# Gate and up products 512 columns wide, issued ahead of the previous expert's down product, in a mixture-of-experts decoder step

## The chip, the cores and the metric

One Trainium2 chip, one core of it. The metric is device time in microseconds of one execution; before the change it is 2191.42 us, the median of three runs (2187.80 to 2191.56).

## The reference, cut to what matters

Two layers of a decoder run over 1032 tokens (1024 prompt tokens and 8 sample tokens), all in float32. A layer is a mixer (input projection, sliding-window attention and a gated convolution, output projection, layer norm) and then a hierarchical mixture of experts. The change touches the experts alone:

```
def hier_moe(x, ...):                      # x: 1032 tokens x 1024
    grp    = argmax of 4 group probabilities
    top_i  = the 2 best of the group's 8 experts     # 32 experts in all
    gate   = p(group) * renormalised p(expert)
    for each expert e, over the tokens that chose it:
        h = silu(x @ w_gate[e]) * (x @ w_up[e])      # 1024 x 512 each
        y[token] += gate * (h @ w_down[e])           # 512 x 1024
```

w_gate, w_up and w_down of one expert are 2 MiB each. Every layer reads all 32 experts, 192 MiB.

## The kernel before, in words

The kernel has one program per engine: SyncE (SP) issues the weight transfers, TensorE (PE) multiplies and turns, ScalarE (ACT) and VectorE (DVE) evict, GpSimd (POOL) issues gathers and scatters of rows. They are tied by semaphores, and each engine works strictly in the order written for it.

The 32 experts of a layer are sorted by how many tokens chose them, and get a fixed place e in the order. A place has one of three sizes: 96 rows (MID), 64 rows (HALF) or 128 rows (P, in the code `rows == P`). Places 0 and 1 are MID; then MID and HALF alternate; places 14 and 15 are P. A HALF expert uses half of PE's columns for gate and the other half for up at the same time, so that two matmuls run side by side; a MID expert does that for its first 64 rows, and its last 32 rows ("the quarter", L853 to L858) go as four side by side, each 256 columns wide. Every float32 matmul stands as two instructions in the trace.

For each expert e the kernel has these steps:

- POOL gathers the rows (`gather`, L1916) and later adds the results to the token array in DRAM (`scatter`, L1933). Both are indirect transfers. A scatter waits until the one before it has landed.
- PE turns the gathered rows (`gathered`, L845) into banks 0 and 1; ACT (L1159) and DVE (L1640) evict them.
- PE makes the gate and up products (`gate_up`, L849). For MID and HALF the 512 hidden columns are cut into two halves q of 256 each, bank 2 + q; a half is 8 accumulating steps of a gate matmul (L876) and an up matmul (L878). For P they are L872.
- ACT takes silu of each half (L1176; the quarter's L1167), DVE multiplies by up and the token's gate (L1660; L1649).
- PE turns the gated values (`hidden_turned`, L884; L891 for the quarter, L900), one half into bank 4 and one into bank 5; ACT evicts bank 4 (L1184, L1187), DVE bank 5 (L1669).
- PE makes the down products (`down`, L904): L921 and L923 are 512 wide and side by side, L928 is the quarter (bank 5), L915 the P form. ACT (L1198, L1201) and DVE (L1677) evict.

The order on PE (`pair`, L933) is gate_up(e), the first half of hidden_turned(e), gathered(e+1), the second half, down(e). For the last six experts (from `TAIL` = 26, L967 to L985) it is already gate_up(e), gathered(e+1), down(e-1), hidden_turned(e).

The weights have three buffers for gate and up and two for down. SP issues them in this order, each behind the release of the buffer it writes (L476 to L479):

```
for n in range(3, NE):
    gate_up_in(n, n % 3, ranked_expert(n))             # waits for gate_up(n - 3)
    down_in(n - 1, (n - 1) % 2, ranked_expert(n - 1))  # waits for down(n - 3)
```

All go into one hardware queue over 16 DMA engines. Before a product PE waits for its weights (L863, L864, L907).

Of the kernel before, what the change touches and what calls it, by code (L numbers as in the profile page):

```python
# [15 lines left out]
P = 128  # L16
DM = 1024
KD = DM // P
# [22 lines left out]
TAIL = NE - 6  # L41
# [5 lines left out]
EARLY_PAIRS = 6  # L47
NBLK = NE + OVER
# [51 lines left out]
def build(nc, a):  # L100

    ctx = ExitStack()
    with ctx:
# [96 lines left out]
        def ws(off, *shape, parts=P):  # L200
# [53 lines left out]
        hid_by_row = hid.rearrange("t (q f j) -> t q j f", q=2, j=2)  # L254
# [26 lines left out]
            "xg_a", "xg_d", "gu_mm", "silu", "h_ready", "dn_mm", "y_a", "y_d", "sc_out0", "sc_out1", "gq_mm", "silu_q", "hq_ready", "y_q", "ht_mm", "ht_a", "ht_d",  # L281
# [18 lines left out]
                "l2_sum", "l2_mean", "l2_square", "act_ev", "silu_q", "y_q", "ht_a", "ot_ev", "ot_half", "ov_silu", "ov_xa", "p_ready", "pt_ev", "rk_exp", "silu",  # L300
# [18 lines left out]
        def _(sp):  # L319
# [37 lines left out]
            for l in range(DEPTH):  # L357
# [104 lines left out]
                def ranked_expert(n):  # L462
                    pair = n // 2
                    if pair == EARLY_PAIRS + 1:
                        col = FIRST + n % 2
                    else:
                        col = (FULL, WIDE)[n % 2] + pair - (1 if pair <= EARLY_PAIRS else 2)
# [55 lines left out]
        def _(pe):  # L523
# [5 lines left out]
            pe.sem_inc(s["gu_mm"], 6)  # L529
# [5 lines left out]
            for l in range(DEPTH):  # L535
# [301 lines left out]
                def gathered(e, slot, turn, rows):  # L837
                    n = NE * l + e
                    pe.wait_ge(s[f"xg_in{slot}"], 16 * (NE // 2 * l + turn + 1))
# [9 lines left out]
                def gate_up(e, slot, slot3, turn3, rows, m):  # L849
                    def quarter():  # L850
                        pe.wait_ge(s["ht_d"], BASE + n)
                        pe.wait_ge(s["y_q"], BASE + NMID * l + m - 1)
                        pe.wait_ge(s["hq_ready"], BASE + NMID * l + m - 1)  # L853
                        for k in range(KD):
                            for t, (w, q) in enumerate(((wu_half, 0), (wu_half, 1), (wg_half, 0), (wg_half, 1))):
                                last = mm(ps[QUART * t:QUART * (t + 1), 5, 0:256], xgT[:, slot, k, HALF:MID],  # L856
                                          w[slot3][q][:, k], start=(k == 0), stop=(k == KD - 1))
                        last.then_inc(s["gq_mm"], 1)  # L858

                    n = NE * l + e  # L860
                    pe.wait_ge(s["xg_a"], BASE + n + 1)
                    pe.wait_ge(s["xg_d"], BASE + n + 1)
                    pe.wait_ge(s[f"wg_in{slot3}"], BASE + 16 * (TURNS3[slot3] * l + turn3 + 1))  # L863
                    pe.wait_ge(s[f"wu_in{slot3}"], BASE + 16 * (TURNS3[slot3] * l + turn3 + 1))  # L864
                    if rows == MID and e <= TAIL:
                        quarter()
                    pe.wait_ge(s["h_ready"], BASE + 2 * n)
                    for q in range(2):
                        if rows == P:
                            for w, at_c in ((wg_half, 0), (wu_half, 256)):  # L870
                                for k in range(KD):
                                    last = mm(ps[:, 2 + q, at_c:at_c + 256], xgT[:, slot, k], w[slot3][q][:, k],  # L872
                                              start=(k == 0), stop=(k == KD - 1))
                        else:
                            for k in range(KD):
                                mm(ps[HALF:P, 2 + q, 0:256], xgT[:, slot, k, 0:HALF], wg_half[slot3][q][:, k],  # L876
                                   start=(k == 0), stop=(k == KD - 1))
                                last = mm(ps[0:HALF, 2 + q, 0:256], xgT[:, slot, k, 0:HALF], wu_half[slot3][q][:, k],  # L878
                                          start=(k == 0), stop=(k == KD - 1))
                        last.then_inc(s["gu_mm"], 1)  # L880
                    if rows == MID and e > TAIL:
                        quarter()

                def hidden_turned(e, q, rows, m):  # L884
                    n = NE * l + e
                    pe.wait_ge(s["ht_a" if q == 0 else "ht_d"], BASE + n)
                    if rows == MID and q == 0:
                        pe.wait_ge(s["hq_ready"], BASE + NMID * l + m)
                        settle(pe, s["pe_passed"])
                        for f in range(2):  # L890
                            tr(ps[:, 4, 256 + f * HALF:256 + (f + 1) * HALF], hidq_by_row[:, f],  # L891
                               ident[0:HALF, 0:HALF])
                    if q == 1:
                        pe.wait_ge(s["y_q"], BASE + NMID * l + (m - 1 if rows == MID else m))
                    pe.wait_ge(s["h_ready"], BASE + 2 * n + q + 1)
                    live = min(rows, HALF) if rows < P else P
                    if rows < P:
                        settle(pe, s["pe_passed"])
                    for f in range(2 * q, 2 * q + 2):
# [1223 lines left out]
```

## Time and profile before

| what | value |
|---|---|
| median of 3 runs | 2191.42 us |
| the profiled execution: span, first to last instruction | 2188.9 us |
| around the span (start and end of the execution), against the median | 2.5 us |
| PE busy | 2025.1 us, 93% |
| VectorE busy | 694.0 us, 32% |
| ScalarE busy | 407.8 us, 19% |
| moved by DMA | 527.49 MB, mean 241 GB/s |

Busy time is the time in which an engine has an instruction of the program running. The expert stage is about 497 to 1063 us in the first layer and 1576 to 2142 us in the second; mixer, routing and norms lie around them. The profile gives the time granted to PE's clock as a share of full speed, and the DMA share as the mean busy share of the 16 DMA engines. The profiled execution's own total time is not listed apart from the three runs; its span is 2.5 us under their median.

### The profile page before, as it was taken

What the parts mean: (1) busy time and instruction counts of PE and PEld (TensorE: products, weight loads), DVE (VectorE), ACT (ScalarE), POOL (GpSimd) and SP (SyncE); (2) the same over time, 40 slices, a digit from 0 to 9 for tenths busy, and PEclk for the clock granted to TensorE, in tenths of its full rate; (3) what the DMA queues carried; (4) which work ended last, traced back from release to release, by engine and by line L of the source; (5) the groups of instructions that cost most, each with busy time, mean ns of one, the idle gap of its engine ahead of it and who ended that gap; (6) DMA issues with size and microseconds to landing.
All of it is one profiled execution on the core that took longest, in us unless ns stands there. A gap on an engine that the chain in (4) does not pass through costs nothing.

```text
span 2188.9 us, 32420 instructions
## 1 busy us (share of the span) xinstructions
PE 2025.1 (93%) x12912; PEld 1206.5 (55%) x12912; DVE 694.0 (32%) x1352; ACT 407.8 (19%) x1048; POOL 295.5 (13%) x312
## 2 busy tenths in 40 slices
PE   8999999989998999999599999999999989998991
PEld 5666655555554664555366666555655446544550
DVE  4512166662111111111483122766611111111114
ACT  2011123301211111111110111233021111111113
POOL 1200011101111111111231000211011111111104
PEclk9999999999999999999799999999999989999996
DMA  6611012358999999999525010223699999999984
GB/s 224 190 33 35 20 41 101 122 218 330 358 375 383 400 371 379 375 370 364 215 85 158 29 39 10 77 83 136 248 360 371 381 385 381 372 383 371 370 330 165
DMA packets 75115, 527.49 MB, mean 241 GB/s; under 512 B 14298, under 2 KB 23386, under 8 KB 50034
## 3 DMA queue, kind: packets, MB, share of 16 engines
q1 hardware_dynamic: 62162, 491.52, 58.4%
q0 software_dynamic: 12800, 33.84, 6.3%
q8 instruction: 107, 1.75, 0.3%
q14 instruction: 46, 0.38, 0.1%
HBM read 485.69 MB, written 54.08 MB: 247 GB/s over the span
## 4 chain that ended last, share of the span: by engine, by line
PE 85%; DMA 5%; DVE 4%; issue 4%; ACT 1%; POOL 0%; SPq 0%; POOLq 0%; DVEq 0%
PE ps L574 19%; PE ps L876 18%; PE ps L921 9%; PE ps L714 9%; PE ps L856 5%; PE ps L555 4%; DMA arena<-in_w_up 3%; PE ps L845 3%; PE ps L872 3%; PE ps L928 3%; PE ps L900 2%; PE ps L915 1%; PE ps L758 1%; DMA ytok<-arena,gidx 1%; PE ps L661 1%
## 5 line engine op out<-in xcount | busy, mean ns | idle before, releaser
L876 PE MATMUL ps<-arena 128*64 128x256 f32 x1920 | 447.6, 389 | 5.6 <-DMA arena<-in_w_up 5.6
L878 PE MATMUL ps<-arena 128*64 128x256 f32 x1920 | 447.9, 389 | 0.0
L574 PE MATMUL ps<-arena 128*128 128x344 f32 x1440 | 421.1, 453 | 0.0
L574 PEld LDWEIGHTS ps<-arena 128*128 128x128 f32 x1440 | 272.0, 190 | 142.9 <-issue 3.6
L876 PEld LDWEIGHTS ps<-arena 128*64 128x64 f32 x1920 | 253.9, 135 | 174.9 <-issue 27.3
L921 PE MATMUL ps<-arena 128*64 128x512 f32 x480 | 243.9, 656 | 46.4 <-issue 45.8
L878 PEld LDWEIGHTS ps<-arena 128*64 128x64 f32 x1920 | 253.4, 134 | 0.0
L923 PE MATMUL ps<-arena 128*64 128x512 f32 x480 | 244.3, 656 | 0.0
L1933 POOL DMA_INDIRECT ytok<-arena,gidx x64 | 92.7, 1449 | 949.9 <-ACT arena L1201 404.4
L1660 DVE SCALAR_TENSOR_TENSOR arena<-ps,gates,arena 64x256 f32<-64x256 f32 (+1 forms) x128 | 61.0, 477 | 451.5 <-ACT arena L1176 451.5
L714 PE MATMUL ps<-arena 128*128 128x512 f32 x448 | 197.6, 599 | 5.0 <-ACT arena L1121 5.0
L921 PEld LDWEIGHTS ps<-arena 128*64 128x64 f32 x480 | 66.9, 150 | 166.8 <-issue 163.0
L1677 DVE COPY arena<-ps 64x512 f32<-64x512 f32 (+1 forms) x64 | 44.4, 693 | 329.7 <-PE ps L928 215.5
L714 PEld LDWEIGHTS ps<-arena 128*128 128x128 f32 x448 | 84.6, 191 | 108.5 <-issue 108.5
L856 PE MATMUL ps<-arena 128*32 128x256 f32 x2048 | 122.7, 389 | 8.6 <-ACT arena L1198 7.2
L1176 ACT ACTIVATE arena<-ps 64x256 f32<-64x256 f32 (+1 forms) x128 | 48.7, 381 | 418.1 <-PE ps L878 360.3
L1043 ACT COPY arena<-ps 128x344 f32<-128x344 f32 x90 | 40.0, 444 | 361.3 <-PE ps L574 324.4
L856 PEld LDWEIGHTS ps<-arena 128*32 128x32 f32 x2048 | 64.0, 108 | 72.9 <-issue 28.4
L555 PE MATMUL ps<-arena 128*128 128x344 f32 x288 | 88.9, 465 | 5.6 <-ACT arena L1049 5.6
L1198 ACT COPY arena<-ps 32x256 f32<-32x256 f32 x128 | 46.3, 362 | 231.3 <-PE ps L928 230.2
L1326 DVE SCALAR_TENSOR_TENSOR arena<-arena,sinT 32x344 f32<-32x344 f32 x120 | 75.6, 630 | 27.8 <-ACT arena L1043 16.5
L1067 ACT ACTIVATE arena<-arena,sm 128x256 f32<-128x256 f32 x128 | 63.4, 496 | 90.6 <-DVEq L1402 90.6
(251 smaller groups left out, 2055.4 us busy)
## 6 DMA issues: line engine op xcount, KB each, us to landing
arena<-in_w_gate SPq DMA_DIRECT2D x64, 2048.0 KB
arena<-in_w_up SPq DMA_DIRECT2D x64, 2048.0 KB
arena<-in_w_down SPq DMA_DIRECT2D x64, 2048.0 KB
arena<-in_w_in SPq DMA_DIRECT2D x36, 512.0 KB, 3.5
arena<-out_y_all SPq DMA_DIRECT2D x16, 512.0 KB, 3.7
xs<-arena SPq DMA_DIRECT2D x16, 512.0 KB, 2.6
ytok<-arena SPq DMA_DIRECT2D x16, 512.0 KB, 3.6
arena<-ytok SPq DMA_DIRECT2D x16, 512.0 KB, 7.3
```

Source lines behind the costliest of these rows:

```text
L555: last = mm(ps[:, c, 0:CH], wring[:, c, k * P:(k + 1) * P], xT[:, k, ch * CH:(ch + 1) * CH], start=(k == 0), stop=(k == KD - 1))
L574: last = mm(ps[:, 3 * half + ch, 0:CH], wring[:, slot, k * P:(k + 1) * P], xT[:, k, ch * CH:(ch + 1) * CH], start=(k == 0), stop=(k == KD ...
L714: last = mm(ps[0:rows, 6 + n, :], mix[:, k, 0:rows], wo[:, k, n * 512:(n + 1) * 512], start=(k == 0), stop=(k == KD - 1))
L845: last = tr(ps[:, k // 4, (k % 4) * P:(k % 4) * P + rows], xg_by_row[slot][0:rows, k], ident[0:rows, 0:rows])
L856: last = mm(ps[QUART * t:QUART * (t + 1), 5, 0:256], xgT[:, slot, k, HALF:MID], w[slot3][q][:, k], start=(k == 0), stop=(k == KD - 1))
L872: last = mm(ps[:, 2 + q, at_c:at_c + 256], xgT[:, slot, k], w[slot3][q][:, k], start=(k == 0), stop=(k == KD - 1))
L876: mm(ps[HALF:P, 2 + q, 0:256], xgT[:, slot, k, 0:HALF], wg_half[slot3][q][:, k], start=(k == 0), stop=(k == KD - 1))
L878: last = mm(ps[0:HALF, 2 + q, 0:256], xgT[:, slot, k, 0:HALF], wu_half[slot3][q][:, k], start=(k == 0), stop=(k == KD - 1))
L921: mm(ps[0:HALF, 6, :], hT[:, f, 0:HALF], wd[slot][:, f, 0:512], start=(f == 0), stop=(f == FD - 1))
L923: last = mm(ps[HALF:P, 7, :], hT[:, f, 0:HALF], wd[slot][:, f, 512:DM], start=(f == 0), stop=(f == FD - 1))
L1326: last = v.scalar_tensor_tensor(rot[to, i % 2], ztmp[of, r % 3, cols], 2.0 * (q % 2) - 1, sinT[of, cols], ALU.mult, ALU.mult)
L1933: g.indirect_dma_start(out=a["ytok"][0], out_offset=bass.IndirectOffsetOnAxis(ap=gidx[0:rows, col:col + 1], axis=0), in_=ys[0:rows, slot], ...
```

## The change

All experts take the order that the last six had. A table `kind(e)` replaces the separate loops. Gate and up are 512 columns wide: for MID and HALF both in bank 2 (gate in its upper 64 partitions, up in the lower), the quarter in bank 3; for P gate in bank 2 and up in bank 3. The gated values are computed by one instruction 512 wide, all turned into bank 4, and evicted by DVE alone. SP's gate and up transfer waits on one more semaphore, the turn of the next rows. On POOL the gather of e+3 stands ahead of the scatter of e.

```diff
 def gate_up_in(n, slot, e):
-    sp.wait_ge(s["gu_mm"], BASE + 2 * (NE * l + n) + 2)
+    sp.wait_ge(s["gu_mm"], BASE + NE * l + n + 1)
+    sp.wait_ge(s["xg_mm"], BASE + NE * l + n + 1)
...
 # PE, gate_up, MID and HALF
-    for q in range(2):
-        for k in range(KD):
-            mm(ps[HALF:P, 2 + q, 0:256], xgT[:, slot, k, 0:HALF], wg_half[slot3][q][:, k], ...)
-            last = mm(ps[0:HALF, 2 + q, 0:256], xgT[:, slot, k, 0:HALF], wu_half[slot3][q][:, k], ...)
-        last.then_inc(s["gu_mm"], 1)
+    for k in range(KD):
+        mm(ps[HALF:P, 2, :], xgT[:, slot, k, 0:HALF], wg[slot3][:, k], ...)
+        last = mm(ps[0:HALF, 2, :], xgT[:, slot, k, 0:HALF], wu[slot3][:, k], ...)
+    last.then_inc(s["gu_mm"], 1)
+    # then, for MID, the quarter as before, into bank 3
...
 # PE, hidden_turned: one pass of all values
-    pe.wait_ge(s["ht_a" if q == 0 else "ht_d"], BASE + n)
-    if q == 1:
-        pe.wait_ge(s["y_q"], BASE + NMID * l + (m - 1 if rows == MID else m))
-    for f in range(2 * q, 2 * q + 2):
-        last = tr(ps[:, 4 + q, (f % 2) * P:(f % 2) * P + live], hid_by_row[0:live, q, f % 2], ...)
+    pe.wait_ge(s["ht_d"], BASE + n)
+    pe.wait_ge(s["h_ready"], BASE + n + 1)
+    for f in range(FD):
+        last = tr(ps[:, 4, f * live:(f + 1) * live], hid_by_row[0:live, f], ident[0:live, 0:live])
...
 # PE, the order of all experts
+    gathered(0)
+    for e in range(NE):
+        gate_up(e)
+        if e < NE - 1:
+            gathered(e + 1)
+        if e > 0:
+            down(e - 1)
+        hidden_turned(e)
+    down(NE - 1)
...
 # DVE evicts all turned values
+    last = v.tensor_copy(hT[:, :, 0:live], ps[:, 4, 0:4 * live].rearrange("p (f t) -> p f t", f=4))
+    if rows == MID:
+        last = v.tensor_copy(hT.rearrange("p (q f) t -> p f q t", q=2)[:, :, :, HALF:MID],
+                             ps[:, 4, 256:384].rearrange("p (f q t) -> p f q t", f=2, q=2))
+    last.then_inc(s["ht_d"], 1)
...
 # POOL
+    gather(0); gather(1); (ranked_ready); gather(2)
+    for e in range(NE):
+        if e < NE - 3:
+            gather(e + 3)
+        scatter(e)
```

ACT and DVE follow PE's order: silu or gating of e, rows of e+1, results of e-1, and on DVE then the turned values of e.

## Rows read from the trace of the kernel before

**Rows 1.** The page, part 4: the chain of waits, shares of the span by engine.
```profile
PE 85%; DMA 5%; DVE 4%; issue 4%; ACT 1%; POOL 0%; SPq 0%; POOLq 0%; DVEq 0%
```

**Rows 2.** By stretch: busy us (instructions) of each engine, granted clock, DMA share, GB/s.
```profile
553.00:1045.00 492.00, 463.37 (x3853) 262.80 (x3854) 74.79 (x155) 84.28 (x219) 66.44 (x55) 0.97 0.99 376
1632.00:2125.00 493.00, 465.19 (x3846) 262.50 (x3846) 73.86 (x154) 83.35 (x217) 65.90 (x54) 0.96 0.99 374
520.00:525.00 5.00, 5.00 (x76) 3.08 (x70) 0.48 (x1) 0.38 (x1) 2.51 (x2) 1.00 1.03 436
```

**Rows 3.** Waits (total us, times, longest), then the chain (start, us, what).
```profile
PE ps L921 <- issue: 45.8, 15, 5.0
...
681.76 4.75 issue
686.52 1.08 PE ps L921
687.64 0.81 PE ps L921
```

**Rows 4.** The chain of waits through experts 4 and 5.
```profile
571.30 3.76 PE ps L856 x64
...
582.47 0.38 PE ps L891 x2
...
585.21 0.42 PE ps L921
...
587.79 1.86 PE ps L928 x32
...
597.43 1.09 PE ps L845 x8
...
602.49 3.76 PE ps L856 x64
```

**Rows 5.** Timeline of PE (start, us, instruction, [idle before, releaser]).
```profile
540.02 3.84 PE L856 MATMUL ps<-arena 128*32 128x256 f32 x64 [1.80 <-ACT arena L1198]
...
1009.88 0.41 PE L876 MATMUL ps<-arena 128*64 128x256 f32 x1 [0.85 <-DMA arena<-in_w_up]
...
1026.90 0.41 PE L876 MATMUL ps<-arena 128*64 128x256 f32 x1 [0.98 <-DMA arena<-in_w_up]
...
1044.85 0.41 PE L876 MATMUL ps<-arena 128*64 128x256 f32 x1 [1.24 <-DMA arena<-in_w_up]
```

**Rows 6.** Groups by line and shape on DVE, 550 to 1000 us.
```profile
L1660 DVE SCALAR_TENSOR_TENSOR arena<-ps,gates,arena 64x256 f32<-64x256 f32 x48 | 22.9, 476 | 156.7 <-ACT arena L1176 156.7
L1677 DVE COPY arena<-ps 64x512 f32<-64x512 f32 x23 | 15.9, 693 | 122.2 <-PE ps L928 86.5 <-PE ps L923 35.8
...
L1669 DVE COPY arena<-ps 128x128 f32<-128x128 f32 x24 | 7.0, 292 | 21.4 <-PE ps L900 21.4
```

**Rows 7.** Timeline of the first expert's start on PE, and SP's transfers.
```profile
498.94 3.84 PE L856 MATMUL ps<-arena 128*32 128x256 f32 x64 [0.70 <-ACT arena L1159]
...
510.41 0.34 SPq L426 DMA_DIRECT2D arena<-in_w_gate  x1
...
530.95 0.34 SPq L426 DMA_DIRECT2D arena<-in_w_gate  x1
...
551.51 0.34 SPq L426 DMA_DIRECT2D arena<-in_w_gate  x1
```

**Rows 8.** By stretch, around the starts of both expert stages.
```profile
525.00:535.00 10.00, 10.00 (x78) 6.13 (x76) 1.71 (x4) 1.67 (x5) 0.00 (x0) 1.00 0.68 221
545.00:555.00 10.00, 10.00 (x80) 6.12 (x78) 1.87 (x5) 1.57 (x5) 0.00 (x0) 1.00 0.68 229
1605.00:1615.00 10.00, 10.00 (x73) 5.70 (x68) 1.71 (x4) 1.67 (x5) 0.00 (x0) 1.00 0.80 271
1625.00:1635.00 10.00, 10.00 (x76) 5.79 (x74) 1.58 (x4) 1.57 (x5) 0.00 (x0) 1.00 0.70 240
531.00:532.00 1.00, 1.00 (x9) 0.93 (x9) 0.48 (x1) 0.57 (x3) 0.00 (x0) 1.00 0.47 98
```

More of the change, by code:

```diff
@@ L47, with kind @@
 EARLY_PAIRS = 6
+RANKED = FIRST + 2 * EARLY_PAIRS
+def kind(e):
+    if e < FIRST:
+        return MID, e, e + 1
+    if e in (RANKED, RANKED + 1):
+        return P, FIRST + e - RANKED, 0
+    pair = (e - FIRST) // 2 - (1 if e > RANKED else 0)
+    return (HALF, WIDE + pair, 0) if e % 2 else (MID, FULL + pair, FIRST + pair + 1)
 NBLK = NE + OVER
@@ L881, in gate_up @@
[L881 to L885, printed above, removed]
-                    pe.wait_ge(s["ht_a" if q == 0 else "ht_d"], BASE + n)
-                    if rows == MID and q == 0:
+                    live = P if rows == P else HALF
+                    pe.wait_ge(s["ht_d"], BASE + n)
+                    pe.wait_ge(s["h_ready"], BASE + n + 1)
+                    if rows < P:
+                        settle(pe, s["pe_passed"])
@@ L948, in _ @@
-                gathered(0, 0, 0, MID)
-                def at_slots(e):
-                    return (e % 3, (e + 1) % 3), (e // 3, (e + 1) // 3)
-                def three_pairs(i, e0, m0):
-                    for j in range(0, 6, 2):
-                        slot3, turn3 = at_slots(e0 + j)
-                        pair(6 * i + e0 + j, 3 * i + (e0 + j) // 2, slot3, (2 * i + turn3[0], 2 * i + turn3[1]),
-                             3 * i + m0 + j // 2, MID, HALF, P)
-                pair(0, 0, *at_slots(0), 1, MID, MID, MID)
@@ L972, in products_out @@
-                def products_out(e):
-                    down(e, e % 2, e // 2, (MID, HALF)[e % 2])
-                def turned(e):
-                    hidden_turned(e, 0, (MID, HALF)[e % 2], e // 2 + 1)
-                    hidden_turned(e, 1, (MID, HALF)[e % 2], e // 2 + 1)
-                products_in(TAIL)
-                turned(TAIL)
-                for e in range(TAIL + 1, NE):
-                    products_in(e)
-                    products_out(e - 1)
-                    turned(e)
@@ L1160, in xg_evict @@
                                    ).then_inc(s["xg_a"], 1)
-                def silu(e, rows, turn=None):
-                    n = NE * l + e
-                    def quarter():
-                        act.wait_ge(s["gq_mm"], BASE + NMID * l + turn)
-                        act.wait_ge(s["hq_ready"], BASE + NMID * l + turn - 1)
-                        nc.scalar.activation(sgq, ps[HALF:P, 5, 0:256], ACT.Silu).then_inc(s["silu_q"], 1)
-                    if rows == MID and e <= TAIL:
-                        quarter()
-                    live = P if rows == P else HALF
-                    for q in range(2):
-                        act.wait_ge(s["gu_mm"], BASE + 2 * n + q + 1 + 6)
-                        act.wait_ge(s["h_ready"], BASE + 2 * n + q - 1)
-                        src = ps[:, 2 + q, 0:256] if rows == P else ps[HALF:P, 2 + q, 0:256]
-                        nc.scalar.activation(sg[0:live, q * 256:(q + 1) * 256], src, ACT.Silu).then_inc(s["silu"], 1)
-                    if rows == MID and e > TAIL:
-                        quarter()
@@ L1193, in y_evict @@
+                        nc.scalar.activation(sgq, ps[HALF:P, 3, 0:256], ACT.Silu).then_inc(s["silu_q"], 1)
+                def y_evict(e):
+                    rows, slot, n = kind(e)[0], e % 2, NE * l + e
                     live = P if rows == P else HALF
```

304 lines of the change are left out of this document (101 added, 203 removed).

## The prediction

> **What bounds the kernel now.** The page's chain of waits comes first, and it names the wrong suspect: 85% of the span is PE and 5% is DMA [rows 1]. A chain follows what ran, not what would have been waited for a moment later, so the next view is the busy time by stretch. From 553 to 1045 us, nearly the whole expert stage of the first layer, the DMA engines were 0.99 busy at 376 GB/s; the second layer has the same stretch at 0.99 and 374 [rows 2]. PE was busy 463 of the 492 us there. So the stage is limited by its weights: 6 MiB (6.29 MB) an expert, in three transfers of 2 MiB. Where weights alone move, the queues reach 436 GB/s, with the engines full as well [rows 2]; the gathers and scatters of rows take the difference.
>
> The detail agrees. PE waited 45.8 us, in 15 pieces, before a down product (L921), with "issue" as the cause [rows 3]. The evictions it needs were over, which leaves the w_down transfer. The pair of experts 4 and 5 ran without such a wait and took 31.2 us, 571.30 to 602.49 [rows 4], or 15.6 an expert. The down product of expert 10 started at 686.52, when its weights were in; the last gate-up product, expert 31, started at 1044.85 and waited for w_up [rows 3, 5]. Between the two the queue delivered g12 to g31 and d11 to d29 (g is the 4 MiB of w_gate and w_up, d the 2 MiB of w_down): 59 transfers of 2 MiB, 19.7 experts, in 358 us, 18.2 us an expert. PE needs 15.6, the loads 18.2. Time in this stage is the landing of the last w_up, plus what follows it.
>
> **The change, part by part.** (1) Products 512 wide. In a MID or HALF expert, 32 steps of 256 columns took 7.4 us, from the quarter's end at 571.30 + 3.76 = 575.06 to 582.47; a 512-wide step (L921) takes 0.42 us [rows 4], so 16 steps with their start take 6.9: 0.5 us less an expert. A 128-row expert has 64 steps now and 32 then, about 1 us less by the same two paces. All of it lies beside the loads, except in the last gate-up of a layer.
>
> (2) Turned values in one bank, evicted by VectorE. DVE's copies of 128x128 take 0.29 us and its gating of 64x256 0.48 [rows 6]; a twice as wide gating lies between 0.48 and 0.96. With results and rows (512 wide, 0.69 each by the nearest row [rows 6]) an expert gives DVE about 3.5 us out of 18. ACT loses two copies. Neither matters: the turning of expert e+1 is not due until a gate-up product, a gather's turn and a down product have run. The wait for the quarter's eviction, 1.80 us twice a layer between two MID experts [rows 5], goes as well, with the loads as its cover.
>
> (3) Order. Until now gate-up of e, turn, down of e; afterwards gate-up of e, the turn of the rows of e+1, down of e-1, turn of e. PE per pair becomes MID 6.9 + 3.76 + 0.9 + 3.6 + 0.9 and HALF 6.9 + 1.1 + 3.6 + 1.9 + 0.5 (quarter, row turns, down, its quarter, turns of the gated values [rows 4]), 30.1 us, 15.0 an expert. Against 18.2 that leaves a wait of some 3 us an expert. It moves from the down product to the gate-up product: in the queue w_down of e-1 stands ahead of w_gate and w_up of e+1, and is in when it is used.
>
> (4) What SP issues. d(e+2) waits for the down product of e, which now ends after the gate-up of e+1, and g(e+4) stands behind it on SP. In the loaded part this is harmless: both are issued some 15 us after u(e+1) has landed, with one whole expert (18 us) still queued in front. The 128-row experts have longer products, but by the same count 10 us stay queued. POOL's gather of e+3 goes ahead of the scatter of e, so it is never later than now. The extra wait of SP on the turn of the next rows puts g3 at 510.9 instead of 510.41 [rows 7], while g2 is still moving.
>
> At the start there is no queue to hide behind. Now the DMA engines run dry twice: in 525 to 535 and 545 to 555 they lose 10 x 0.32 us each, 6.4 together; in the second layer 2.0 and 3.0, 5.0 together [rows 8]. A transfer is busy 0.6 us after its issue (issued 530.95, and the slice 531 to 532 is 0.47 busy) [rows 7, 8]. So g4 runs from 531.55, the first dry spell began at 531.55 - 3.2 = 528.35, and the second (g5, issued 551.51) at 548.9. Then, from 498.94 [rows 7]: gate-up of 0 to 509.7, turn of rows to 510.8, turned values (behind the quarter's silu and gating) to 511.7, gate-up of 1 to 522.6, turn 523.7, down of 0 to 529.2, turned 530.1, gate-up of 2 to 540.9, turn 541.9, down of 1 to 547.5. d2 and g4 move from 529.2 + 0.2 + 0.6 = 530.0, d3 and g5 from 548.3. Without d2 (2.1 MB at 430 GB/s, 4.9 us) and the work x of scatter 0, which come later now, the engines are dry from 523.45 - x: idle 6.55 + x. What then moves takes as long as between 531.55 and 548.9, 17.35, so they are dry again at 547.35, for 0.95. Sum 7.5 + x against 6.4: 1.1 + x. The second layer gives the same by its rows (issue 1610.01, dry 2.0 and 3.0): 1.1 + x. A gather and a scatter together cost what an expert takes beyond its weights, 18.2 - 14.6 = 3.6, so x lies between 0 and 3.6; I take 1.5, near the half. Loss 2.6 a layer. Below nothing it can go too, to about -1, if the down product of 0 ends 2 us sooner than I add up.
>
> (5) The end of a layer. The last six experts already run in the new order, so the last weights meet the same sequence; it is 0.5 us shorter in the gate-up of 31. Against it stands the granted clock. PE waited 4.75 us at 681.76, and the steps after it took 0.81 us instead of 0.42 [rows 3, 4]: half clock, 1.2 GHz. Expert 29 will need 14.0 us where its successor's w_up comes 17.05 us later (1009.88 to 1026.90) [rows 5]: a wait of 3.0 instead of 0.98, after which PE restarts at the low clock and gives away 1.7 to 3.4 us. Gate-up of 30 to gate-up of 31 then takes 16.2 + 1.7 to 3.4 where 17.95 are there: 0 to 1.7 us late. I take 1.0. Net +0.5 a layer, between -0.5 and +3.
>
> The Trainium skill, TensorE: Matmul & The Clock Gate (Part 1, "Wait — 56ns, not 53.3ns?"), puts steps at columns over the clock plus some 2.5 ns. At two passes a step the 512-wide row keeps that pace, and the 256-wide steps (7.4 us for 32) lie above it; by the page alone the widening gives 0.1 us an expert, and the sum would be 0.8 us higher over both layers.
>
> Sum: 2 x (2.6 + 0.5) = +6.2 us, on a profiled execution of 2188.9 span. The median of the runs is 2191.4, and 2.5 us of start and end lie around the span, so the two agree: 2191.4 + 6.2 = 2197.6, say 2198.
>
> **Rivals.** A. *Nothing.* The down product of 0 ends early enough and x is near 0, and the 0.5 us at the end covers the clock: within 3 us of now, 2191. For it: both terms are small against what they are taken from.
>
> B. *PE sets the time after all*, as the chain says, and the queue's 376 GB/s is what is asked of it and no limit. Then the waits (45.8 / 2 = 23 us a layer), the low clock (granted mean 0.97 over 492 us, 15 us) and 1.1 us a pair (15) come back: 53 a layer, 2085; half of it 2138. Against it stands a DMA share of 0.99 while PE waits. It decides if the share falls below 0.95 in the loaded stretch.
>
> The Trainium skill, DMA: Bandwidth & Descriptors ("Where 436 GB/s comes from"), puts the ceiling at 435 GB/s. The 436 of weights alone agrees; that a queue with gathers in it could do the same is not shown by any row.
>
> C. *The low clock after every wait.* If each gate-up product starts at half clock, PE needs 15.0 + 3.4 = 18.4 an expert, no less than the loads; the waits go, PE drops behind in places, and the last two experts of a layer lose 3.4 each. With x at 3.6 that is +11 a layer, 2213; half of it, 2202, is as likely. It decides where a wait begins to cost the clock: after 1.24 us the first step still took 0.41 us, after 4.75 the steps took 0.81 [rows 3, 5], and the new waits of about 3 lie between.
>
> The Trainium skill, TensorE: Matmul & The Clock Gate (Part 1, "HAM oscillation — how this bites in real kernels"), says that such waits make each tile start cold; after the 4.75 us wait the trace agrees.
>
> **How the numbers follow.** Forecast 0.50 (its own range 2193 to 2204), A 0.17, B 0.13, C 0.20. 0.2% is 4.4 us, what a measurement of this kernel can tell from no change. Slower by more: all of C and 0.36 of the forecast, 0.56. Within: 0.14 of A and 0.13 of the forecast, 0.27. Faster: B, and 0.04 from the lower edges of A and forecast, 0.17. The range 2187 to 2211 leaves out B and the worst of C.
>
> **What would show it.** Right: in both stretches of rows 2 the DMA share stays at 0.97 or more; no wait at the down product, instead waits for w_up before most gate-up products, 2 to 5 us; one long dry spell near 522 to 530 in place of two; the last gate-up starts near 1048 and not 1044.85; PE's busy time in the stage falls, its clock is lower. Wrong: the last w_up lands before 1043 or after 1053 (the load pace is not fixed), or DMA idles after 600 us (SP's later issue starves it).

## The result, and the profile after

The changed kernel takes 2195.62 us, the median of seven runs (2192.09 to 2198.57). Seven runs of the kernel before beside them have a median of 2191.32 (2187.78 to 2193.97). The ratio is 1.0024, with a 95% interval of 1.0014 to 1.0035: 4.3 us slower, where 6.2 slower was forecast. The forecast has its sign, its size and most of its terms. One step on the way missed, the idle time at the start of a layer: it was put at 7.5 us and more against 6.4, and it came out at 5.3. That the loads were late by nearly the forecast 2.6 us all the same was luck.

The page of the kernel after, the chain's shares by engine:

```profile
PE 66%; DMA 25%; DVE 4%; issue 2%; ACT 1%; SPq 1%; POOL 0%; POOLq 0%; DVEq 0%
```

The chain now says DMA 25% where it said 5% [rows 1]. The load on the queues hasn't grown. The new order only makes PE wait at a point that the view can name. By stretch, for the kernel after (columns as in [rows 2]):

```profile
500.00:565.00 65.00, 65.00 (x530) 28.28 (x528) 12.66 (x28) 11.42 (x26) 7.80 (x7) 1.00 0.91 340
520.00:530.00 10.00, 10.00 (x84) 4.64 (x78) 2.35 (x5) 2.89 (x7) 0.00 (x0) 1.00 0.47 158
540.00:550.00 10.00, 10.00 (x74) 3.99 (x72) 1.57 (x4) 2.23 (x6) 1.44 (x1) 1.00 0.95 344
553.00:1045.00 492.00, 452.42 (x2916) 194.36 (x2916) 72.72 (x135) 68.36 (x148) 64.97 (x53) 0.95 0.99 375
990.00:1060.00 70.00, 64.29 (x428) 26.92 (x428) 9.86 (x19) 8.44 (x19) 7.72 (x6) 0.93 0.81 310
1582.00:1647.00 65.00, 65.00 (x530) 28.14 (x528) 12.71 (x28) 11.42 (x26) 7.78 (x7) 1.00 0.92 340
```

In the two long stretches of [rows 2] the DMA share is still 0.99, at 375 GB/s. PE's busy time fell from 463 to 452 us, its granted clock from 0.97 to 0.95. The dry spell (a stretch in which the DMA engines idle) is single now: 520 to 530 is half empty (0.47, so 5.3 us idle), and 540 to 550, near where the second was, is at 0.95. The same two start stretches of the kernel before:

```profile
500.00:565.00 65.00, 61.40 (x616) 35.10 (x607) 12.56 (x32) 12.56 (x35) 7.40 (x7) 1.00 0.91 353
1582.00:1647.00 65.00, 61.40 (x584) 35.41 (x582) 10.53 (x27) 13.61 (x37) 7.34 (x6) 1.00 0.92 361
```

The share is what it was, 0.91 and 0.92, but fewer bytes moved: 353 to 340 GB/s over 65 us is 0.85 MB, and 361 to 340 is 1.37 MB. At the loaded pace of 376 GB/s that is 2.2 and 3.6 us. The queues of the first layer's stretch (packets, MB, share of the 16 engines' time; q1 carries the weights), for the kernel before, the kernel after, and `order_old`, a version below that keeps the rest of the change and puts the down products of experts 0 to 25 back in their former place:

```profile
q1 hardware_dynamic: 1479, 21.61, 83.0%
...
q1 hardware_dynamic: 1407, 20.53, 83.3%
...
q1 hardware_dynamic: 1490, 21.79, 87.7%
```

The weight queue itself moved 5% fewer bytes in the same share, before against after; the rows took 6.9% and 7.7%, 0.5 us more. `order_old` needs as much time for a byte as the kernel after, and has less idle time.

The waits of PE over the whole execution (total us, times, longest), kernel after:

```profile
PE ps L877 <- DMA arena<-in_w_up: 79.4, 35, 4.2
```

The wait that stood before the down product (45.8 us in 15 pieces [rows 3]) is gone. The gate-up product waits for w_up, 79.4 us in 35 pieces, about one expert in two, and the long ones stand ahead of MID experts. The timeline of PE at the end of both layers, kernel after, and of the second layer, kernel before (columns as in [rows 5], whose last rows are the first layer before):

```profile
991.72 0.61 PE L877 MATMUL ps<-arena 128*64 128x512 f32 x1 [3.45 <-DMA arena<-in_w_up]
1010.29 0.61 PE L877 MATMUL ps<-arena 128*64 128x512 f32 x1 [0.55 <-DMA arena<-in_w_up]
1027.58 1.08 PE L877 MATMUL ps<-arena 128*64 128x512 f32 x1 [3.08 <-DMA arena<-in_w_up]
...
1028.46 1.06 PE L877 MATMUL ps<-arena 128*64 128x512 f32 x1
...
1046.64 0.64 PE L877 MATMUL ps<-arena 128*64 128x512 f32 x1
...
2094.97 1.08 PE L877 MATMUL ps<-arena 128*64 128x512 f32 x1 [2.28 <-DMA arena<-in_w_up]
...
2112.07 0.61 PE L877 MATMUL ps<-arena 128*64 128x512 f32 x1 [1.28 <-DMA arena<-in_w_up]
...
2128.53 0.61 PE L877 MATMUL ps<-arena 128*64 128x512 f32 x1
```

```profile
2109.07 0.41 PE L876 MATMUL ps<-arena 128*64 128x256 f32 x1 [1.17 <-DMA arena<-in_w_up]
...
2125.72 0.44 PE L876 MATMUL ps<-arena 128*64 128x256 f32 x1
```

After the wait of 3.08 us the steps start 0.86 us apart (1027.58 to 1028.46) until 1033.4, at 1.2 GHz, and 0.43 apart from then on. After the 2.28 us before 2094.97 it is the same for 3.4 us, until 2098.3. After the 3.45 before 991.72 the first step still starts at full speed, and from 992.2 to 996.0 the steps are slow. After 0.55 and 1.28 us none of the 16 steps is slowed, and none after a wait as long as 2.97 us in the second layer:

```profile
2076.32 0.61 PE L877 MATMUL ps<-arena 128*64 128x512 f32 x1 [2.97 <-DMA arena<-in_w_up]
...
2076.77 0.59 PE L877 MATMUL ps<-arena 128*64 128x512 f32 x1
```

The Trainium skill, TensorE: Matmul & The Clock Gate (Part 1, "HAM oscillation — how this bites in real kernels"), tells of a kernel with DMA waits of some 3 to 5 us in which every next tile starts cold. The trace agrees after 3.08 us; after 3.45 the tile starts warm and turns cold 0.5 us later, and after 2.97 it stays warm.

SP's timeline (issue time, us, transfer) marks a stage: it begins with the issue of g2 and ends with the reload of the token rows. Kernel after, then kernel before:

```profile
496.99 0.35 SPq L439 DMA_DIRECT2D arena<-in_w_gate  x1
...
527.42 0.34 SPq L447 DMA_DIRECT2D arena<-in_w_down  x1
528.59 0.34 SPq L439 DMA_DIRECT2D arena<-in_w_gate  x1
...
546.67 0.34 SPq L439 DMA_DIRECT2D arena<-in_w_gate  x1
...
1072.56 2.74 SPq L514 DMA_DIRECT2D arena<-ytok  x6
...
1579.08 0.36 SPq L439 DMA_DIRECT2D arena<-in_w_gate  x1
...
2154.95 2.54 SPq L514 DMA_DIRECT2D arena<-ytok  x5
```

```profile
497.99 0.35 SPq L426 DMA_DIRECT2D arena<-in_w_gate  x1
...
517.97 0.34 SPq L434 DMA_DIRECT2D arena<-in_w_down  x1
...
1071.12 2.30 SPq L505 DMA_DIRECT2D arena<-ytok  x5
...
1578.32 0.36 SPq L426 DMA_DIRECT2D arena<-in_w_gate  x1
...
2152.70 2.27 SPq L505 DMA_DIRECT2D arena<-ytok  x5
```

The first w_down that waits for a release, d2, went out 20.0 us after g2 and now goes out after 30.4. Counted from g2, a stage falls into three parts. Beside the two profiles stands a repetition of the changed kernel (`after_again`, below):

| from g2, us | before, layer 1 / 2 | after | after_again |
|---|---|---|---|
| gate-up of 30 starts (all six waited for w_up) | 528.91 / 530.75 | 530.59 / 532.99 | 532.23 / 533.41 |
| from there to gate-up of 31 | 17.95 / 16.65 | 19.06 / 16.46 | 18.95 / 17.96 |
| from there to the reload of the rows | 26.27 / 26.98 | 25.92 / 26.42 | 26.12 / 26.07 |
| stage | 573.13 / 574.38 | 575.57 / 575.87 | 577.30 / 577.44 |

The loads are late by 1.7, 2.2, 3.3 and 2.7 us, 2.5 as a mean. PE adds 1.1, 1.0 and 1.3 us where it fell to half clock in the gate-up of 30, and -0.2 where it did not (layer 2 of after): 0.8 as a mean. The shorter end gives back 0.35, 0.56, 0.15 and 0.91, 0.5. That is 2.8 us a layer, 5.6 in all: 3.9 in the first profile, 7.2 in the second. The profiled spans are 3.0 and 7.0 above that of before (2191.9 and 2195.9 against 2188.9).

### The profile page after: what moved, and what is told of

It is laid out like the page before. It is cut to its first block, busy times and chain, and to the rows that moved or that the text cites. A ratio compares the mean times of both kernels' runs of the same rounds, so it can differ in the third digit from the quotient of the medians.

```text
span 2191.9 us, 27833 instructions
## 1 busy us (share of the span) xinstructions
PE 2009.5 (92%) x10864; PEld 1053.7 (48%) x10864; DVE 694.7 (32%) x1320; ACT 373.4 (17%) x888; POOL 296.4 (14%) x312
## 4 chain that ended last, share of the span: by engine, by line
PE 66%; DMA 25%; DVE 4%; issue 2%; ACT 1%; SPq 1%; POOL 0%; POOLq 0%; DVEq 0%
DMA arena<-in_w_up 24%; PE ps L583 19%; PE ps L877 11%; PE ps L723 9%; PE ps L922 5%; PE ps L564 4%; PE ps L886 3%; PE ps L871 3%; PE ps L854 2%; PE ps L930 2%; PE ps L767 1%; DMA ytok<-arena,gidx 1%; PE ps L670 1%; PE ps L694 1%; PE ps L682 1%
## 5 line engine op out<-in xcount | busy, mean ns | idle before, releaser
L877 PE MATMUL ps<-arena 128*64 128x512 f32 x960 | 463.5, 639 | 80.9 <-DMA arena<-in_w_up 79.4
L879 PE MATMUL ps<-arena 128*64 128x512 f32 x960 | 464.3, 640 | 0.0
L877 PEld LDWEIGHTS ps<-arena 128*64 128x64 f32 x960 | 135.7, 147 | 343.2 <-issue 339.9
L1573 DVE SCALAR_TENSOR_TENSOR arena<-ps,gates,arena 64x512 f32<-64x512 f32 (+1 forms) x64 | 47.6, 743 | 590.9 <-ACT arena L1126 590.9
L922 PE MATMUL ps<-arena 128*64 128x512 f32 x480 | 218.7, 598 | 3.6 <-ACT arena L1142 3.6
L924 PE MATMUL ps<-arena 128*64 128x512 f32 x480 | 218.7, 598 | 0.0
L879 PEld LDWEIGHTS ps<-arena 128*64 128x64 f32 x960 | 135.7, 147 | 0.0
L1126 ACT ACTIVATE arena<-ps 64x512 f32<-64x512 f32 (+1 forms) x64 | 38.1, 595 | 559.9 <-PE ps L879 507.4
L922 PEld LDWEIGHTS ps<-arena 128*64 128x64 f32 x480 | 60.9, 136 | 107.5 <-issue 102.8
L1249 DVE SCALAR_TENSOR_TENSOR arena<-arena,sinT 32x344 f32<-32x344 f32 x120 | 76.3, 636 | 29.3 <-ACT arena L1001 16.5
L854 PEld LDWEIGHTS ps<-ident,arena 96*128 96x128 f32 (+2 forms) x512 | 62.0, 202 | 37.0 <-issue 36.9
```

The source lines that it names most:

```text
L854: last = tr(ps[:, k // 4, (k % 4) * P:(k % 4) * P + rows], xg_by_row[slot][0:rows, k], ident[0:rows, 0:rows])
L877: mm(ps[HALF:P, 2, :], xgT[:, slot, k, 0:HALF], wg[slot3][:, k], start=(k == 0), stop=(k == KD - 1))
L879: last = mm(ps[0:HALF, 2, :], xgT[:, slot, k, 0:HALF], wu[slot3][:, k], start=(k == 0), stop=(k == KD - 1))
L922: mm(ps[0:HALF, 6, :], hT[:, f, 0:HALF], wd[slot][:, f, 0:512], start=(f == 0), stop=(f == FD - 1))
L924: last = mm(ps[HALF:P, 7, :], hT[:, f, 0:HALF], wd[slot][:, f, 512:DM], start=(f == 0), stop=(f == FD - 1))
L1249: last = v.scalar_tensor_tensor(rot[to, i % 2], ztmp[of, r % 3, cols], 2.0 * (q % 2) - 1, sinT[of, cols], ALU.mult, ALU.mult)
```

## The experiments

The theory after the result: the order costs time only where the queue is short, at the start of a layer, and the low clock adds a little at its end. Its rivals: the end is the larger term; the new order costs throughput all along the stage; or the width and the single bank are what slowed it. Every version below keeps POOL's gather ahead of the scatter and SP's extra wait, so what these two do was not tested alone.

**1. The late release at the start, and the clock at the end.** Each kernel is built on the changed one. `start_old` gives experts 0 and 1 the former place of the down product, everything else stays:

```diff
+def down_first(e):
+    return e < 2
 ...
-    if e > 0:
+    if e > 0 and not down_first(e - 1):
         down(e - 1)
     hidden_turned(e)
+    if down_first(e):
+        down(e)
```

with the same edit for the evictions of results on ACT and DVE.

> The changed kernel, but experts 0 and 1 run their down product straight after their own turned values, so that the transfers of w_down 2 and 3 are released a gate-up product earlier. Theory (late release at the start costs 1 to 3 us a layer): 4 to 8 us below the changed kernel, so 2188 to 2191, since the shorter products also release gate 4 and 5 about 1 and 2.5 us sooner than before the change; DMA dry time before 560 us in the first layer 3.5 to 5 us. Rival (the loss lies at the end of the layer, in the low clock alone): no change against the changed kernel, 2194 to 2197. Rival (the change costs in the loaded stretch): no change either.

Measured: 2191.37 us, just above the expected 2188 to 2191, ratio 1.0003 (0.9994 to 1.0011). By the ratios the start accounts for 1.0024 - 1.0003 = 0.0021, or 4.6 us: all of the slowdown within the intervals, which are some 2 us to either side. By stretch, start_old:

```profile
520.00:530.00 10.00, 9.68 (x98) 4.78 (x94) 2.06 (x4) 1.46 (x3) 1.81 (x2) 1.00 0.92 370
560.00:570.00 10.00, 10.00 (x78) 3.98 (x80) 1.12 (x2) 2.38 (x6) 2.42 (x2) 1.00 0.80 293
```

The dry spell at 520 is gone (0.92), and a smaller one stands at 560 to 570 (0.80; that slice was 1.02 in the changed kernel): the switch of order after expert 1 releases the next w_down (d4, 64.7 us after g2) late, while the queue is still short. That is why the next steps went further.

`order_old` uses the former order up to expert 25, so of the change there remain the width, the single bank, POOL's order, SP's extra wait and the place of the next rows' turn:

```diff
 def down_first(e):
-    return e < 2
+    return e < NE - 6
```

> The 512-wide products and the one bank of turned values kept, the order of before for experts 0 to 25 (down product of e before the gate-up of e+1, the last six in the new order). Theory: width and bank are worth nothing beside the loads, except 0.5 us at the end and an earlier release at the start: 2187 to 2192, the last product's start and the clock at the end as in the kernel before. Waits are again before the down product. Rival (width or VectorE's eviction costs something): 2195 or more.

Measured: 2186.23 us, ratio 0.9984 (0.9975 to 0.9993), just under what either theory gave. The rest of the change, with the down products in their former order, saves 0.0016, or 3.5 us. The order then costs 1.0024 - 0.9984 = 0.0040, or 9 us. By stretch, and SP's issues, order_old:

```profile
500.00:565.00 65.00, 61.88 (x512) 27.04 (x510) 13.31 (x29) 11.42 (x26) 8.34 (x7) 0.99 0.98 363
```

```profile
497.27 0.35 SPq L443 DMA_DIRECT2D arena<-in_w_gate  x1
...
528.79 0.34 SPq L443 DMA_DIRECT2D arena<-in_w_gate  x1
```

PE waits before the down product again (L926, 25.5 us in 10 pieces). The gain is at the start. From g2 the weights g4 and g5 go out after 31.5 and 50.4 us; in the kernel before it is 530.95 - 497.99 = 33.0 and 53.5 [rows 7]. While the queue is short, PE's pace sets the issue. From g3 to g4 it takes 18.9 us in order_old and 20.5 before, 1.6 less, and the parts add up to 1.5: the wait of 1.80 us between MID experts is gone [rows 5], a gate-up is 0.4 shorter, and a wait of 0.7 for DVE's eviction ahead of the down product is new. The start stretch moves 363 GB/s, share 0.98, against 353 and 0.91. Against the changed kernel the shares are 0.98 to 0.91 in the first layer and 0.99 to 0.92 in the second: 0.07 of 65 us is 4.6 us of idle engines a layer, 9 in all, as much as the order costs by the ratios. So the order's cost is idle time at the start.

`tail_warm` keeps PE busy ahead of experts 29, 30 and 31, so that the waits there don't cost the clock. The products go to a bank nobody reads at that time:

```diff
+def warm(n):
+    for _ in range(n):
+        mm(ps[:, 3, 0:256], ident[:], masks[:, 0, :], start=True, stop=True)
 ...
+    warm({NE - 3: 3, NE - 2: 3, NE - 1: 1}.get(e, 0))
     gate_up(e)
```

> The changed kernel with products into an idle bank while PE waits for the weights of experts 29, 30 and 31 (3, 3 and 1 pairs, some 2.4, 2.4 and 0.8 us). Theory (the low clock after the wait makes PE late for the last w_up): granted clock 1.00 from 990 to 1060 us, the last gate-up starts within 0.5 us of w_up's landing, 1 to 3 us less than the changed kernel, 2192.5 to 2194.5. Rival (loss only at the start): 2195 to 2196, no change.

Measured: 2194.94 us, ratio 1.0022 (1.0013 to 1.0031), against 1.0024 of the changed kernel: an effect of less than the interval, and less than expected. The edit worked on the clock, and hardly on the time. By stretch, tail_warm:

```profile
990.00:1060.00 70.00, 65.05 (x442) 28.30 (x442) 10.11 (x19) 9.93 (x23) 7.72 (x6) 0.98 0.83 317
```

The clock of the last 70 us is 0.98 instead of 0.93, and the first product of expert 30 takes 0.61 instead of 1.08 us. In its trace the gate-up of 31 starts 16.9 us after that of 30 in both layers, where the four stages of the table have 16.5 to 19.1. The table puts the half clock at 0.8 us a layer, 1.6 in all; 0.0002, or 0.4 us, came back by the ratio. The intervals reach over both, so this term is small and its size is not settled by the timing.

`start_tail` has both edits.

> Both: down products of experts 0 and 1 early and PE kept busy in its last three waits. Theory: the two gains add, 2186 to 2189.5, below the kernel before by 0.1 to 0.25 percent. Rival (either term is not real): it equals the better of the two single edits.

Measured: 2190.23 us, ratio 0.9999 (0.9990 to 1.0007): slower than the 2186 to 2189.5 expected, and 1.1 below start_old, which the intervals don't separate. The term of the tail had been put too high in it, and the start is not fully mended by two experts.

**2. Is it the order as such, or only the order while the queue is short?** `first6_old` uses the former order for experts 0 to 5 alone (`return e < 6`). If the order only hurts until the queue is deep, 20 experts of the new order must be free.

> The changed kernel with experts 0 to 5 in the old order and all others in the new one. Theory (only the queue's depth at the start counts, and after about 65 us the order is free): no dry slice below 0.9 between 500 and 640 us, and the time of the old order throughout, 2185.5 to 2188. Rival (the new order costs in the loaded stretch too): it stays near the version with two such experts, 2190 to 2192.

Measured: 2185.42 us, ratio 0.9969 (0.9957 to 0.9981). It is as fast as order_old or faster. By stretch, and PE's waits, first6_old:

```profile
520.00:530.00 10.00, 10.00 (x99) 4.73 (x96) 1.50 (x3) 1.25 (x4) 1.51 (x1) 1.00 0.84 339
560.00:570.00 10.00, 9.03 (x46) 3.69 (x44) 1.63 (x3) 2.13 (x5) 2.42 (x2) 0.96 1.00 390
1582.00:1647.00 65.00, 61.88 (x506) 26.96 (x504) 12.24 (x27) 11.40 (x26) 8.30 (x7) 0.97 0.99 364
```

```profile
PE ps L881 <- DMA arena<-in_w_up: 64.7, 28, 4.4
```

PE still waits for w_up, 64.7 us in 28 pieces where the changed kernel had 79.4 in 35, and the time is 11 us less than that of the changed kernel run beside it (`after_again`, below). So neither the new order in the loaded part nor its waits cost anything that shows, and the rival of a cost all along the stage falls. The spell at 560 is gone (1.00), and the second layer's start stands at 0.99 where both kernels had 0.92. In the first layer a slice of 0.84 remains, against the expectation; the same instructions gave 0.95 there in order_old's trace (520 to 530). The clock makes the difference. Ahead of a MID expert's down product PE waits 0.7 us for DVE wherever the former order is kept. In the first layer of this trace and of those of order_old_warm and order_old_narrow, PE ran on at half clock for some 4 us after each of the first three such waits, which delays the releases; in order_old, and in the first three of the second layer of order_old_warm, it did not. From order_old_warm:

```profile
530.97 0.75 PE L926 MATMUL ps<-arena 128*64 128x512 f32 x1 [0.72 <-DVE arena L1599]
...
531.51 1.06 PE L926 MATMUL ps<-arena 128*64 128x512 f32 x1
```

`order_old_warm` is order_old with the busy products of tail_warm.

> The 512-wide products and the one bank in the old order (down product of e before the gate-up of e+1 up to expert 25), and PE kept busy in its last three waits with products into an idle bank. Theory: the old order with these products measured 2186.2; the end of a layer (last w_up to the reload of the rows) was 28.0 and 27.9 us in it and 26.4 to 27.0 where PE was kept busy, so 1 to 3 us less in all: 2183 to 2185.5. Rival (the busy wait only moves the clock): 2186, no change.

Measured: 2185.36 us, ratio 0.9976 (0.9967 to 0.9984). 0.9 us under order_old, inside the intervals. It and first6_old are the two fastest versions, and faster than both kernels of the study.

`after_again` is the changed kernel unaltered, run beside these.

> The changed kernel once more, unchanged, as the base line of this group and a second profile of it: 2194 to 2196.5 by every theory; its dry spell near 522 to 528 us again; whether the last gate-up product is late at the end of a layer depends on where the low clock falls, so that may differ from the first profile.

Measured: 2196.52 us, ratio 1.0026 (1.0016 to 1.0035). The slowdown and its picture return: 520 to 530 has a share of 0.48, the end a clock of 0.93. From g2, the gate-up of 30 starts after 532.2 (1029.09 - 496.86) and 533.4 us (2115.51 - 1582.10), 3.3 and 2.7 later than in the kernel before.

`order_old_narrow` is order_old with two sets of 256 columns in the one bank:

```diff
-    for k in range(KD):
-        mm(ps[HALF:P, 2, :], xgT[:, slot, k, 0:HALF], wg[slot3][:, k], ...)
-        last = mm(ps[0:HALF, 2, :], xgT[:, slot, k, 0:HALF], wu[slot3][:, k], ...)
+    for q in range(2):
+        cols = slice(q * 256, (q + 1) * 256)
+        for k in range(KD):
+            mm(ps[HALF:P, 2, cols], xgT[:, slot, k, 0:HALF], wg[slot3][:, k, cols], ...)
+            last = mm(ps[0:HALF, 2, cols], xgT[:, slot, k, 0:HALF], wu[slot3][:, k, cols], ...)
```

> The old order with the one bank of turned values, but the gate and up products of MID and HALF experts in two sets of 256 columns again (in the same bank). Theory (a narrower product releases each early gate buffer 0.4 to 0.5 us later, and is 0.5 us longer at each layer's end, all else being beside the loads): 1.5 to 3 us above the same order with wide products, 2187.5 to 2189.5. Rival (width is worth nothing at all, and the gain over the kernel before is that of the removed wait between experts): 2186.

Measured: 2188.11 us, ratio 0.9988 (0.9977 to 0.9999): 0.0004 above order_old by the ratio, 1.9 us by the medians, with intervals that overlap. SP's issues in order_old_narrow; then, in the second layer, the first step of a MID expert's gate-up and the quarter behind it, order_old_narrow and order_old:

```profile
496.48 0.35 SPq L443 DMA_DIRECT2D arena<-in_w_gate  x1
...
529.59 0.34 SPq L443 DMA_DIRECT2D arena<-in_w_gate  x1
```

```profile
1599.96 0.43 PE L883 MATMUL ps<-arena 128*64 128x256 f32 x1
...
1607.02 0.43 PE L892 MATMUL ps<-arena 128*32 128x256 f32 x4
```

```profile
1595.34 0.64 PE L881 MATMUL ps<-arena 128*64 128x512 f32 x1
...
1602.36 0.43 PE L890 MATMUL ps<-arena 128*32 128x256 f32 x4
```

g4 and g5 go out 33.1 and 53.7 us after g2, as before the change. That looks like the width at work, but order_old_warm, 512 wide, had 33.0 and 53.6 too, and both had a clock of 0.92 over the start stretch (0.99 in order_old): at an equal clock the width moves the issues by 0.1 us. The steps agree. The 32 steps of 256 columns take 7.06 us (1599.96 to 1607.02), the 16 of 512 take 7.02 (1595.34 to 1602.36), where the kernel before took 7.4 [rows 4]. So the 0.4 us that a gate-up gained is not the width. Two things were different in the kernel before and are alike in these two: it read the weights through `wg_half` and `wu_half`, which take two of every four columns, where these read adjoining columns, and it used a second bank. Which of the two costs the 0.4 us was not tested.

**3. What bounds the middle.** Two kernels load a fraction of the weights and compute on what is in the buffers. `before_light` is the kernel before, `after_light` the changed one:

```diff
-    sp.dma_start(wg[slot], a["w_gate"][l, e].rearrange("(p k) f -> p k f", p=P), ...)
+    k = KD if n < 3 else 1
+    sp.dma_start(wg[slot][:, 0:k], a["w_gate"][l, e].rearrange("(p k) f -> p k f", p=P)[:, 0:k], ...)
 ...
+    k = FD if n < 2 else 1       # w_down, and w_up as w_gate
```

> The kernel before with most of the weights left out: from expert 3 on an eighth of w_gate and w_up is loaded, from expert 2 on a quarter of w_down, and the rest of each buffer keeps an earlier expert's values. The loads are then no limit, and PE sets the pace. Theory: the waits before down products and the low clock after them go, about 38 us a layer: 2110 to 2125, a pair of experts every 31.2 us all through. Rival (PE sets the time already): within 10 us of 2191.

> The changed kernel with the same weights left out (an eighth of w_gate and w_up from expert 3, a quarter of w_down from expert 2). Theory: with the loads gone the change shows its worth on PE, 1.1 us a pair plus 1.8 us twice a layer plus 1 us for each 128-row expert: 35 to 48 us below the light form of the kernel before, a pair every 30.1 us. Rival (the order or VectorE's evictions cost PE something): less than 25 us below it.

Measured: 2115.67 us (ratio 0.9658, 0.9642 to 0.9674) and 2071.92 us (0.9458, 0.9442 to 0.9473). By stretch, before_light, then after_light:

```profile
600.00:950.00 350.00, 350.00 (x2946) 201.73 (x2944) 57.20 (x118) 63.78 (x164) 52.41 (x43) 1.00 0.38 98
```

```profile
600.00:950.00 350.00, 350.00 (x2332) 148.74 (x2328) 58.21 (x108) 53.74 (x116) 53.84 (x44) 1.00 0.38 101
```

Once the weights are there PE is busy without a gap and at full clock, and the changed kernel is the faster by 43.75 us: 1.4 a pair of experts over 32 pairs. On the chain a pair takes 30.4 us after (619.37 to 649.76) and 31.2 before (617.33 to 648.51), 0.8 apart; the rest of the 1.4 lies at the starts and in the wide experts and wasn't separated. So the change does speed PE up, by some ten times what the whole kernel lost, and the loads cover all of it. The loads add 2189.7 - 2115.7 = 74 us to PE's own time in the kernel before.

**4. What else is in the queue.** Built on the changed kernel, `few_scatter` adds only 16 rows of each expert's result (`rows = 16` ahead of the indirect transfer), and `few_gather` fetches only 16 rows from expert 2 on.

> The changed kernel with each scatter cut to 16 rows (instead of 96, 64 or 128), all weights loaded; most results are left out. Theory (an expert's load time is 14.6 us of weights and 3.6 of gathers and scatters): if scatters are half or more of the 3.6, the pace falls from 18.2 to 16.6 or less and the time by 80 to 130 us. Rival (the 376 GB/s is a limit of the weight transfers themselves): less than 20 us.

> The changed kernel with each gather from expert 2 on cut to 16 rows, scatters and weights whole; the rows left out keep an earlier expert's values. Theory: the other part of the 3.6 us, a pace of 16.6 to 17.6 us an expert and 25 to 100 us less, together with the scatters' part no more than what would bring the loads to PE's own pace. Rival (weights are limited by themselves): less than 10 us.

Measured: 2120.01 us (0.9677, 0.9660 to 0.9695) and 2125.74 us (0.9703, 0.9687 to 0.9719). The scatters were put at 80 us and more, and gave 1.0024 - 0.9677 = 0.0347, or 76: missed on the low side. The gathers gave 0.0321, or 70, within the expected width. By stretch, the changed kernel, then few_scatter:

```profile
650.00:1000.00 350.00, 320.34 (x1968) 137.09 (x1964) 49.95 (x92) 46.90 (x101) 46.61 (x38) 0.95 1.00 380
```

```profile
650.00:1000.00 350.00, 338.03 (x2182) 145.59 (x2178) 54.78 (x101) 51.34 (x111) 47.17 (x41) 0.98 1.01 398
```

The engines stay full and the rate rises from 380 to 398 GB/s, and to 397 in few_gather at a share of 1.00. Each is 1.2 us an expert, over 64 experts for the scatters and 60 for the gathers. The rows cost the queue more than any part of the change moves. The Trainium skill, DMA: Bandwidth & Descriptors ("Where 436 GB/s comes from"), puts the ceiling at 435 GB/s. The trace agrees in the stretch in which weights move alone, at 436 [rows 2]; the loaded stretch, with rows in the queue, stays at 375.

## Why the prediction was right, and where it missed

**What bounds the kernel.** Right. The share stayed at 0.99, PE lost 11 us of work in the first stage, and with light loads PE alone would let the change win 44 us. Rival B, PE as the bound at 2085 to 2138, falls.

**(1) Width.** PE's work fell nearly as forecast: a pair of the light kernels takes 30.4 against 31.2 us, where the text had 30.1 and 31.2. The cause was not the width: 32 steps of 256 columns take 7.06 us and 16 of 512 take 7.02, and only the steps of the kernel before, with their other view of the weights and second bank, took 7.4. The smaller figure that the prediction gives beside its own, 0.1 us an expert, is the one that the runs bear out for the width alone. And "all of it lies beside the loads" was wrong at the start of a layer. There the queue is short and SP issues on PE's releases, so PE's pace is the loads' pace. In the former order the faster pace shows in g4 and g5, and all that is not the order is worth 3.5 us. The sum for the start was made with PE's new, shorter paces, so that gain was inside it without being named. Against a kernel that has all but the order, the order costs 9 us, and the forecast's 5.2 was meant as the net of the two.

**(2) Turned values.** Right for the new order. In the groups by line on DVE, 550 to 1000 us, kernel after:

```profile
L1573 DVE SCALAR_TENSOR_TENSOR arena<-ps,gates,arena 64x512 f32<-64x512 f32 (+1 forms) x25 | 18.6, 743 | 238.7 <-ACT arena L1126 238.7
```

the gating takes 0.74 us, between the bounds 0.48 and 0.96, the turned values take 0.45, and DVE still idles most of the stage. In the former order the one bank does cost PE: 0.7 us of waiting before a down product, as above.

**(3) Place of the wait.** Right in kind, wrong in pattern. No wait at the down product, waits for w_up at gate-up. But "before most gate-up products" is 35 of 64: long and short ones take turns (3.45, 0.55, 3.08 above). Most of that is in the prediction's own sums, 14.0 us for a HALF and 16.1 for a MID expert, which it averaged: PE was through with expert 29 (HALF) 14.2 us after its gate-up began (1010.29 to 1024.50), and with expert 30 (MID) after 16.5 (2112.07 to 2128.53). Steps at half clock after a wait use up some of the next one on top.

**(4) The start.** The size came out: 2.6 a layer forecast, 2.5 measured at the start of gate-up 30. SP's times were close too. d2 and g4 were put at 529.4, which is 31.4 after g2, and went out 30.4 and 31.6 after it; g5 was put at 49.7 and came at 49.7. The idle time is the step that missed. The engines were to be idle for 9.0 us (7.5 and x = 1.5) instead of 6.4, but the one spell holds 5.3 us in 520 to 530, where 6.55 + x = 8.05 was forecast, no second spell of 0.95 shows, and the share over the start stretch is 0.91 in both kernels. Idle time did not grow, so by this step alone the loads would not have been late. What fell is the bytes moved at that share, worth 2.2 and 3.6 us, and nearly all of it in the weight queue (21.61 to 20.53 MB at 83%). `order_old` splits the two. It has the low rate too (21.79 MB in 87.7%), so the rate comes with what it shares with the changed kernel, among it POOL's earlier gathers, and not with the order of the down products. Which part does it was not tested. The order brought the idle time: 4.6 us a layer against order_old. Before the change there had been as much idle time for another reason, PE's slower pace, so it cancels in the comparison with the kernel before. The agreement of 2.5 with 2.6 is luck, though each release went out within 1 us of its forecast.

That harm is confined to a short queue was also right: first6_old kept the new order for 20 middle experts at no cost. No idle time of the DMA engines shows in the loaded part (share 0.99 and 1.00).

**(5) The end.** Right within its own bounds. Forecast was -0.5 and +1.0 in each layer, measured -0.5 and +0.8. The wait before expert 30, forecast at 3.0 us, was 3.08, 3.18 and 3.23 in three stages, and each of these ran on at half clock; in the fourth it was 1.28, and nothing was lost. The 1.7 to 3.4 us that a restart was to give away stood on no row; the half clock made the gate-up of 31 late by 1.0 to 1.3. The last gate-up began 549.65 us after g2, 2.8 later than before, where the text had it 3.2 later. Rival C, the low clock after every wait at 2202 to 2213, had its mechanism but not its reach: the clock fell after most of the long waits and few of the short, and in the loaded stretch what it cost was taken up by the next wait. Rival A, nothing, lay within 3 us of 2191, up to 1.0014; both intervals of the changed kernel exclude no change, and their low ends, 1.0014 and 1.0016, lie at A's edge.

**The sum.** +6.2 forecast; 5.6 by the parts over two profiles, 4.3 and 5.6 by the medians of the two comparisons. No term is off by more than 0.2 us a layer as a mean, though the largest was reached by another way than the one told, and single stages differ among themselves by 1.6.

## What to carry to other kernels

In a stage bound by loads, ask of each reordering when buffers are released rather than how busy the engine is, and ask it separately for the first few tiles, where no queue hides a late release; there a shorter wait or a faster step on the engine helps too. A new order can then be used from the tile on at which the queue is deep, as in the version with the former order for six experts, at 0.9969 of the time before. When a version changes the width together with the view and the bank, a run with the width alone is needed before the gain is put down to it. And a chain of waits that turns from PE to DMA says where the wait is named, not that the load grew.

## What the runs showed of the hardware

- Rows in the weight queue are dear. Taking most of the scattered rows away saved 76 us in 64 experts, of the gathered rows 70 us in 60, while the engines stayed full in both and the rate rose only from 380 to 398 GB/s.
- Float32 steps on two side-by-side tiles run at the same pace at 256 and at 512 columns: 7.06 us for 32 steps of 256 and 7.02 for 16 of 512. With the interleaved view of the weights and two banks, 32 steps of 256 took 7.4.
- A DMA share does not fix a rate: the two kernels moved 353 and 340 GB/s at a share of 0.91 in the same 65 us.
- The length of a wait did not tell whether the clock would fall. It fell after 3.45, 3.08 and 2.28 us in the kernel after, not after 2.97, 1.28 and 0.55; in order_old_warm it fell after 0.72 us at 530.97, and not after 0.71 at 1606.80. In these traces it came back after 2.8 to 6 us.
- It did not always fall with the first product: after 3.45 us the second step followed the first by 0.45 us, at full speed, and the slow ones began then. The duration of the first product alone doesn't tell whether a wait cost the clock.
